# Moving the later token thirds, near and gate units of a projection into the recurrent stage of a decoder layer

## The chip, the cores and the metric

One Trainium2 chip; the program runs on all 8 of its cores at once, each with its own tokens. The time is the device time of the slowest core in microseconds. Engines in this text: TensorE (PE in the profile, PEld its weight loads), VectorE (DVE), ScalarE (ACT), GpSimd (POOL) and SyncE (SP), which issues nearly all DMAs.

## The reference

One layer of a hybrid decoder, for a prompt of 1024 tokens and 8 samples of 4 tokens:

```python
f = _swiglu(_rmsnorm(h, ffn1_pre_g), ffn1_wg, ffn1_wu, ffn1_wd)
h = h + 0.5 * _rmsnorm(f, ffn1_post_g)
u = _rmsnorm(h, mix_pre_g)
c_q, c_kv, k_pe, rw, gates = jnp.split(u @ w_in, IN_SPLITS, axis=-1)
...
o_lat = attend(q_lat, q_pe, c_kv, k_pe)
o_a = jnp.einsum("bshr,rhv->bshv", o_lat, lw["w_uv"]).reshape(b, s, MLA_HEADS * V_DIM) @ lw["w_oa"]
xr = rw + (prev - rw) * rwkv_mu
o_b, wkv_new = _rwkv7(xr, wkv0, lw)
...
mix = jax.nn.sigmoid(g_a) * o_a + jax.nn.sigmoid(g_b) * o_b
h = h + _rmsnorm(mix @ w_out, mix_post_g)
...
```

Here o_a is latent attention (prompt: causal; sample: over a paged cache), and `_rwkv7` goes token by token: S = S w + (S a) b + v k, y = S r. A second feed-forward block of the same form and a gated per-layer embedding follow. The model width is 1024, the feed-forward width 2816. The projection w_in gives 14 units of 128 channels for the recurrent part (rw), 16 for the gates, 3 for c_q, 2 for c_kv and 1 for k_pe. Attention reads c_kv and k_pe, the recurrence reads rw; neither needs the other. The gates, c_q and the recurrence's r and output gate are needed for a core's own tokens only.

## The kernel before

Each core computes keys and the recurrence for all tokens up to its own, and the rest for its own 128 tokens and its 4 sample tokens. Its columns are T = 1032 tokens in three blocks ("thirds") of TB = 344; the own tokens lie at 896 to 1027 in the last block. All is 32-bit. A wide product is made of three matmuls on split operands (`mm3`, lines 96 to 100: weight high x input high, weight high x input low, weight low x input high); the split of a weight unit (128 x 1024) is one copy on ScalarE (high) and one subtraction on VectorE (low, line 439 in the handover). A narrow product (132 or 134 columns) is a plain matmul on unsplit weights, shown as two records.

The stages follow each other, each a block with a barrier at its end: first feed-forward block with handover and projection (`ffn_phase`), latent projections, prompt attention, sample attention, the recurrent stage (`rwkv_phase`), the tail.

**Handover and projection.** `Handover` (from line 276) turns the feed-forward output, 24 pieces m (8 chunks of channels x 3 thirds), into h and into the split, scaled input u of the projection: VectorE scales piece m (line 383), GpSimd adds the residual (390), ScalarE makes the high part (396), VectorE the low part of m - 6 (403). `InputTail` (line 500) then runs 12 full units, all three thirds each, on split operands in two triple banks, and 8 near units for the last 134 tokens only, on plain operands (`NearUnits`). Results times the norm's factor go to SBUF (c_q, c_kv, k_pe, lines 553 to 569) or through two slots to DRAM (`proj`).

**Recurrent stage.** The tokens are cut into tiles of 128: tile 0 is the sample's 4 tokens, tiles 1 to 8 the prompt. A planner (`RwkvSchedule`, line 1989) writes one list of jobs; each engine runs its own jobs of it in the list's order. In step i the list holds, merged evenly: the preparation of tile i + 1 (kinds "diff" to "bt", mostly VectorE and ScalarE, TensorE for "wa" and "norm"), the solution of tile i (products of keys, transposes "turn", and five levels "off"/"grow" of a triangular inverse, made of 32x32 and 32x64 matmuls, lines 2724, 2732, 2747), and the chain of tile i - 1 (two times rowv, row, sv, u, state, through which the state goes from chunk to chunk). The next step's first product, "prodb" (2704), waits for "bt" (VectorE, 2540). The 16 gate units, 8 chunks each, are spread between the jobs (`add_gates`, 2008); a unit's sum lies in one fixed bank, and ScalarE empties it (2391) before the next unit begins. SP loads a tile (1925) once VectorE has mixed an earlier one, with two or three weight units after it (2826). Inputs, masks and small constants of the stage are loaded and partly mixed during sample attention (`early.sp_loads`, `pool_mix`, `act_gates`); the stage starts with clearing and copying masks (2450 to 2460).

**Tail.** Merging: 8 units from oa and ob into four banks (2933); VectorE multiplies with the gates' sigmoid (3055), which ScalarE makes at the stage's start (3005). Then output product, second feed-forward block, embedding; weights come through a ring of 12 units.

Of the kernel before, what the change touches and what calls it, by code (L numbers as in the profile page):

```python
# [43 lines left out]
N_IN = 20  # L44

KEPT_FULL = [U_CKV, U_CKV + 1, U_KPE]
FULL_UNITS = KEPT_FULL + [U_RW + u for u in (4, 5, 6, 7, 8, 9, 10, 11, 12)]
KEPT_NEAR = [U_CQ, U_CQ + 1, U_CQ + 2]
NEAR_UNITS = KEPT_NEAR + [U_RW + u for u in (0, 1, 2, 3, 13)]
IN_ORDER = FULL_UNITS + NEAR_UNITS  # L50

N_MASKS = 8
# [145 lines left out]
class WideBuffers:  # L198


    def __init__(self, nc, ctx, name):
# [5 lines left out]
        self.rb = sb("rb", [P, T])  # L207
# [56 lines left out]
def act_hi(act, x, g, hi, c, hi_ready):  # L264

    act.activation(hi[:, c, :], x[:, c, :], ACT.Copy, scale=g[:, c:c + 1]).then_inc(hi_ready, 1)


def dve_lo(dve, x, g, hi, lo, c, hi_ready, lo_ready):

    dve.wait_ge(hi_ready, c + 1)
    dve.scalar_tensor_tensor(out=lo[:, c, :], in0=x[:, c, :], scalar=g[:, c:c + 1], in1=hi[:, c, :],  # L272
                             op0=ALU.mult, op1=ALU.subtract).then_inc(lo_ready, 1)


class Handover:
# [8 lines left out]
    def __init__(self, nc, ctx, name, env, x, buf, u_hi, u_lo, g_next, old, g_col, coef, res, h_out, stored):  # L285
        self.env, self.x, self.u_hi, self.u_lo, self.g_next = env, x, u_hi, u_lo, g_next
# [106 lines left out]
    def act_hi(self, act, m):  # L393
        d, t = self.place(m)
        act.wait_ge(self.old_added, m + 1)
        act.activation(self.u_hi[:, d, t], self.x[:, d, t], ACT.Copy, scale=self.g_next[:, d:d + 1])\
            .then_inc(self.hi_ready, 1)
        self.act_square(act, 1, m)

    def dve_lo(self, dve, m):  # L400
        d, t = self.place(m)
        dve.wait_ge(self.hi_ready, m + 1)
        dve.scalar_tensor_tensor(out=self.u_lo[:, d, t], in0=self.x[:, d, t], scalar=self.g_next[:, d:d + 1],
                                 in1=self.u_hi[:, d, t], op0=ALU.mult, op1=ALU.subtract).then_inc(self.lo_ready, 1)


class NextUnits:
# [4 lines left out]
    def __init__(self, nc, ctx, name, src, raw, w_hi, w_lo, loaded, hi_done, lo_done, down_tile):  # L412
        self.src, self.raw, self.hi, self.lo = src, raw, w_hi, w_lo
# [5 lines left out]

    def load(self, sp, i):  # L420
        if i > 0:
            sp.wait_ge(self.lo_done, self.before - 2 if i == 1 else self.before if i == 2 else self.before + i - 2)
        sp.dma_start(self.raw[:, self.RAW[i % 3], 0:KC * P], self.src(i)).then_inc(self.loaded[self.RAW[i % 3]], 16)

    def split_hi(self, act, i):
# [3 lines left out]
        elif 2 <= i < 4:  # L429
            act.wait_ge(self.down_tile, self.tiles)  # L430
        elif i >= 4:
            act.wait_ge(self.used, i + 1)
        act.activation(self.hi[:, self.SPLIT[i % 4], :], self.raw[:, self.RAW[i % 3], 0:KC * P], ACT.Copy)\
            .then_inc(self.hi_done, 1)

    def split_lo(self, dve, i):
        dve.wait_ge(self.hi_done, self.before + i + 1)
        slot = self.SPLIT[i % 4]
        dve.tensor_tensor(self.lo[:, slot, :], self.raw[:, self.RAW[i % 3], 0:KC * P], self.hi[:, slot, :],
# [5 lines left out]
    def mm(self, pe, out, i, c, x_hi, x_lo, t):  # L445
        slot, w = self.SPLIT[i % 4], slice(c * P, (c + 1) * P)
        return mm3(pe, out, self.hi[:, slot, w], self.lo[:, slot, w], x_hi[:, c, t], x_lo[:, c, t], c == 0, c == KC - 1)


class NearUnits:  # L450

    RAW = 6

    def __init__(self, nc, ctx, name, src, units, u_hi, u_lo, scaled):
        self.src, self.units, self.u_hi, self.u_lo, self.scaled = src, units, u_hi, u_lo, scaled
        self.raw = ctx.enter_context(nc.sbuf_tensor(f"{name}_raw", [P, self.RAW, KC * P], F32))
        self.u = ctx.enter_context(nc.sbuf_tensor(f"{name}_u", [P, KC, LIVE - NEAR_AT], F32))
        self.loaded = [ctx.enter_context(nc.semaphore(f"{name}_loaded{r}")) for r in range(self.RAW)]  # L460
        self.joined = ctx.enter_context(nc.semaphore(f"{name}_joined"))

    def place(self, n):
        m = n - len(FULL_UNITS)
        return m % self.RAW, m // self.RAW

    def load(self, sp, n):
        r, turn = self.place(n)
        if turn:

            sp.wait_ge(self.units.used, 5 + n - self.RAW)
        else:

            sp.wait_ge(self.units.down_tile, self.units.tiles)
        sp.dma_start(self.raw[:, r, :], self.src(n)).then_inc(self.loaded[r], 16)

    def pool_join(self, pool, hand):

        pool.wait_ge(self.units.down_tile, self.units.tiles)
        pool.wait_ge(hand.lo_ready, hand.POS)  # L480
        pool.tensor_tensor(self.u[:, :, :], self.u_hi[:, :, NEAR_AT:LIVE], self.u_lo[:, :, NEAR_AT:LIVE],
                           ALU.add).then_inc(self.joined, 1)

        pool.wait_ge(self.joined, 1)
        pool.wait_ge(hand.rb_ready[1], NTB)
        rb = hand.rb[:, OWN_AT:LIVE].rearrange("p (a t) -> p a t", a=1).broadcast_to([P, KC, W])
        pool.tensor_tensor(self.scaled[:, :, :], self.u[:, :, OWN_AT - NEAR_AT:], rb, ALU.mult).then_inc(self.joined, 1)
        pool.wait_ge(self.joined, 2)

    def ready(self, pe, n):  # L490
        r, turn = self.place(n)
        pe.wait_ge(self.joined, 1)
        pe.wait_ge(self.loaded[r], 16 * (turn + 1))

    def mm(self, pe, out, n, c):
        return pe.matmul(out, self.raw[:, self.place(n)[0], c * P:(c + 1) * P], self.u[:, c, :],
                         start=c == 0, stop=c == KC - 1)


class InputTail:  # L500


    RING = 2

    def __init__(self, w_units, proj, near_u, out_stored):
        self.w_units, self.proj, self.near_u, self.out_stored = w_units, proj, near_u, out_stored
        kept = KEPT_FULL + KEPT_NEAR
        self.kept = [u in kept for u in IN_ORDER]

        self.ring_no = [sum(not k for k in self.kept[:n]) for n in range(N_IN)]  # L510
        self.slots = [self.RING + kept.index(u) if k else self.ring_no[n] % self.RING
                      for n, (u, k) in enumerate(zip(IN_ORDER, self.kept))]
        self.stores = [sum(not k and self.ring_no[n] % self.RING == r for n, k in enumerate(self.kept))
                       for r in range(self.RING)]

    def columns(self, n):
        return slice(0, T) if n < len(FULL_UNITS) else slice(NEAR_AT, LIVE)

    def src(self, i):
        return self.w_units[IN_ORDER[i]]  # L520

    def enter(self, nc, ctx, hand, units, near, ps, psd):
        self.hand, self.units, self.near, self.ps, self.psd = hand, units, near, ps, psd
        self.out = hand.x
# [2807 lines left out]
```

## Time and profile before

| | us |
|---|---|
| median of 3 runs | 1734.18 |
| lowest run | 1733.05 |
| the profiled execution, its own time | 1727.33 |
| its span on the slowest core | 1725.5 |
| spans of the 8 cores | 1707.4 to 1725.5 |
| busy: TensorE | 1593.0 |
| busy: VectorE | 665.4 |
| busy: ScalarE | 389.0 |
| busy: GpSimd | 103.5 |

Busy times are sums over the span. TensorE's are of modelled ends: its matmuls overlap, so the distance from one start to the next says more than a matmul's own length, and a busy TensorE can run at either of two clocks. The granted clock stands beside it as a share of full speed.

### The profile page before, as it was taken

How to read it: one execution, taken by the hardware profiler on the slowest of the kernel's cores; microseconds unless marked ns; L12 is line 12 of the kernel's file. 1: busy time of each engine (PE TensorE's matmuls, PEld its weight loads, DVE VectorE, ACT ScalarE, POOL GpSimd, SP SyncE). 2: the span in 40 equal slices, each digit the busy share in tenths (PEclk: the TensorE clock that was granted, in tenths of full speed). 3: DMA queues.
4: the chain of work that ended last, by engine and by line, in shares of the span. 5: the costliest groups of instructions: out<-in, count | busy, mean ns of one | idle time of the engine just before them, and what ended most of it. 6: DMA issues, size and time to landing. Idle time of an engine off the chain costs nothing. (4 is left out here: it accounts for less than half of the span.)

```text
span 1725.5 us, 37555 instructions; the slowest of 8 cores (1707.4 to 1725.5 us)
## 1 busy us (share of the span) xinstructions
PE 1593.0 (92%) x17068; PEld 1468.8 (85%) x17068; DVE 665.4 (39%) x1172; ACT 389.0 (23%) x695; POOL 103.5 (6%) x110
## 2 busy tenths in 40 slices
PE   7999999999999999998999887957998989879996
PEld 5899999999999999986999646736777777779995
DVE  3334525535335345269421333535433444221003
ACT  5211111111111111126200133433323322121003
POOL 0000000000000000005100013211001011000000
PEclk9999999999999999999999889956667678789998
DMA  5211111111112111213222506440111100165880
GB/s 152 73 38 37 50 62 37 49 33 66 37 38 70 42 38 49 75 61 81 80 91 83 142 15 218 106 150 27 40 40 40 40 28 28 45 212 198 292 291 13
DMA packets 60142, 140.92 MB, mean 82 GB/s; under 512 B 14728, under 2 KB 29232, under 8 KB 59696
## 3 DMA queue, kind: packets, MB, share of 16 engines
q1 hardware_dynamic: 57680, 129.09, 23.5%
q0 software_dynamic: 2304, 9.44, 1.7%
q8 instruction: 135, 2.21, 0.5%
q14 instruction: 23, 0.19, 0.0%
HBM read 131.85 MB, written 6.64 MB: 80 GB/s over the span
## 5 line engine op out<-in xcount | busy, mean ns | idle before, releaser
L98 PE MATMUL f_psg<-f_u_hi,f_w_hi 128*128 128x344 f32 x672 | 219.5, 327 | 19.5 <-DVE f_u_lo L272 12.3
L98 PE MATMUL f_psu<-f_u_hi,f_w_hi 128*128 128x344 f32 x672 | 216.3, 322 | 0.0
L100 PE MATMUL f_psg<-f_u_hi,f_w_lo 128*128 128x344 f32 x672 | 216.1, 322 | 0.0
L99 PE MATMUL f_psg<-f_u_lo,f_w_hi 128*128 128x344 f32 x672 | 216.1, 322 | 0.0
L99 PE MATMUL f_psu<-f_u_lo,f_w_hi 128*128 128x344 f32 x672 | 216.0, 321 | 0.0
L100 PE MATMUL f_psu<-f_u_hi,f_w_lo 128*128 128x344 f32 x672 | 216.0, 321 | 0.0
L98 PE MATMUL f_psd<-f_hid_hi,f_w_hi 128*128 128x344 f32 x528 | 171.1, 324 | 2.2 <-DVE f_w_lo L738 1.5
L99 PE MATMUL f_psd<-f_hid_lo,f_w_hi 128*128 128x344 f32 x528 | 169.2, 320 | 0.0
L100 PE MATMUL f_psd<-f_hid_hi,f_w_lo 128*128 128x344 f32 x528 | 169.2, 320 | 0.0
L722 ACT ACTIVATE f_w_hi<-f_raw 128x1024 fp32r<-128x1024 f32 x65 | 67.6, 1054 | 395.7 <-PE f_psg L100 146.1
L98 PEld LDWEIGHTS f_psg<-f_u_hi,f_w_hi 128*128 128x128 f32 x672 | 127.3, 189 | 29.6 <-issue 16.0
L907 DVE TENSOR_TENSOR c_x<-c_x,f_psd 128x344 f32<-128x344 f32 x240 | 122.7, 512 | 63.8 <-PE f_psd L100 63.2
L726 DVE TENSOR_TENSOR f_w_lo<-f_raw,f_w_hi 128x1024 fp32r<-128x1024 f32 x55 | 66.5, 1224 | 178.8 <-ACT f_w_hi L722 178.8
L99 PEld LDWEIGHTS f_psg<-f_u_lo,f_w_hi 128*128 128x128 f32 x672 | 127.5, 190 | 0.2
L98 PEld LDWEIGHTS f_psu<-f_u_hi,f_w_hi 128*128 128x128 f32 x672 | 127.2, 189 | 0.5 <-issue 0.5
L100 PEld LDWEIGHTS f_psg<-f_u_hi,f_w_lo 128*128 128x128 f32 x672 | 127.5, 190 | 0.0
L100 PEld LDWEIGHTS f_psu<-f_u_hi,f_w_lo 128*128 128x128 f32 x672 | 127.5, 190 | 0.0
L99 PEld LDWEIGHTS f_psu<-f_u_lo,f_w_hi 128*128 128x128 f32 x672 | 127.3, 189 | 0.0
L98 PEld LDWEIGHTS f_psd<-f_hid_hi,f_w_hi 128*128 128x128 f32 x528 | 99.3, 188 | 6.7 <-DVE c_x L907 2.2
L99 PEld LDWEIGHTS f_psd<-f_hid_lo,f_w_hi 128*128 128x128 f32 x528 | 99.5, 189 | 0.2
L100 PEld LDWEIGHTS f_psd<-f_hid_hi,f_w_lo 128*128 128x128 f32 x528 | 99.3, 188 | 0.0
L2971 PE MATMUL tl_psw<-tl_u,ws_raw 128*128 128x132 f32 x704 | 84.4, 279 | 2.8 <-DVE tl_u L3078 2.8
(415 smaller groups left out, 2224.2 us busy)
## 6 DMA issues: line engine op xcount, KB each, us to landing
ws_raw<-in_tail_units SPq DMA_DIRECT2D x92, 512.0 KB, 5.0
f_raw<-in_ffn_gu SPq DMA_DIRECT2D x44, 512.0 KB, 4.4
f_raw<-in_ffn_d SPq DMA_DIRECT2D x22, 512.0 KB, 4.3
ws_raw<-in_w_in_units SPq DMA_DIRECT2D x16, 512.0 KB, 9.7
f_raw<-in_w_in_units SPq DMA_DIRECT2D x12, 512.0 KB, 4.2
proj<-c_x SPq DMA_DIRECT2D x9, 516.0 KB, 2.9
c_x<-in_x SPq DMA_DIRECT2D x8, 516.0 KB, 10.3
c_old<-in_x SPq DMA_DIRECT2D x12, 344.0 KB, 3.6
```

Source lines behind the costliest of these rows:

```text
L98: pe.matmul(out, w_hi, x_hi, start=start, stop=False)
L99: pe.matmul(out, w_hi, x_lo, start=False, stop=False)
L100: return pe.matmul(out, w_lo, x_hi, start=False, stop=stop)
L722: act.activation(w_hi[:, slot, :], raw[:, slot, :], ACT.Copy).then_inc(hi_done, 1)
L726: dve.tensor_tensor(w_lo[:, u % 3, :], raw[:, u % 3, :], w_hi[:, u % 3, :], ALU.subtract).then_inc(lo_done, 1)
L907: dve.tensor_tensor(a, a, ps_d[:, n % 2, 0:TB], ALU.add).then_inc(added, 1)
L2971: mm = pe.matmul(ps_w[:, 2 * (n % 2) + a, 0:W], stream.block(unit, c), u[:, c, :], start=c == 0, stop=c == KC - 1)
```

## The change

The order of the stages becomes: feed-forward block with handover and the first third of the projection; recurrent stage; latent projections; prompt attention; sample attention; tail.

- `FirstUnits`/`InputTail`: only tokens 0 to 343 are projected before the recurrent stage, for 12 units, in four banks, one third at a time. u is kept as `first` (this third) and `later` (the two others, `Columns`), and GpSimd makes a plain, normed copy of u for the near tokens.
- `FillUnits`: the rest, 48 unit parts, runs in the recurrent stage: 18 split thirds of recurrent units, 5 near recurrent units, 6 split thirds of c_kv and k_pe, 3 near c_q units, 16 gate units. Weights are loaded once more for each part into three slots; split in halves on ScalarE and VectorE; all parts share one bank. VectorE evacuates split parts, ScalarE near ones; every part is stored to DRAM, gates too.
- `RwkvSchedule`: the sample tile moves from first to seventh place. `add_fill` gives step i the parts up to SHARES[i] and deals their chunks, by assumed costs, over all TensorE jobs of the step. `add_loads` writes SP's stores and loads into the same list. Tile inputs come through two slots instead of three, and a tile that reaches into a later third waits for its stores to land.
- Mixing of the lora inputs moves from sample attention into the job list; masks come by small DMAs issued in the feed-forward stage. Small buffers are shared or moved; sample tile and last tile have their own.
- Latent projections read c_q, c_kv and k_pe back from DRAM; the tail loads the gates (1056 KB) before h. The tail's weight ring starts in sample attention and holds no gate weights.

```diff
+FIRST_UNITS = [U_RW + 12] + [U_RW + u for u in range(4, 12)] + [U_CKV, U_CKV + 1, U_KPE]
...
 class InputTail:
+    def evac(self, dve, n):
+        dve.wait_ge(self.units.used, n + 1)
...
+        dve.tensor_tensor(self.hand.x[:, n % 3, 0:TB], self.banks[n % 4][:, 0:TB], self.hand.rb[:, 0:TB], ALU.mult)\
+            .then_inc(self.unit_out, 1)
+    def pe_unit(self, pe, n, after):
+        self.units.ready(pe, n)
+        if n < 4:
+            pe.wait_ge(self.hand.rb_ready[0], n - 1)
+        wait(pe, self.unit_out, n - 3)
+        for c in range(KC):
+            mm = self.units.mm(pe, self.banks[n % 4][:, 0:TB], n, c, self.hand.u)
...
                     hand.dve_lo(dve, m - 6)
...
-                    if m == 15:
-                        nexts.split_lo(dve, 2)
-                    if m == 18:
-                        nexts.split_lo(dve, 3)
-                    if m == 14:
+                    if m == 17:
                         hand.dve_diagonal(dve, 1, 0)
-                    if m == 22:
+                    if m in (14, 15, 18, 21, 24, 27, 29):
+                        nexts.split_lo(dve, {14: 2, 15: 3, 18: 4, 21: 5, 24: 6, 27: 7, 29: 8}[m])
+                    if m in (21, 22, 23, 25, 28):
+                        tail.evac(dve, {21: 0, 22: 1, 23: 2, 25: 3, 28: 4}[m])
+                    if m == 26:
                         hand.dve_diagonal(dve, 1, 1)
...
+class FillUnits:
...
+        rw = [U_RW + 12] + [U_RW + NPAIR + k for k in range(2 * NPAIR)]
+        self.units = [(k, 1) for k in rw] + [(k, 2) for k in rw] + [(U_RW + k, 0) for k in (0, 1, 2, 3, 13)]
+        self.units += [(k, b) for b in (1, 2) for k in (U_CKV, U_CKV + 1, U_KPE)] + [(U_CQ + k, 0) for k in range(3)]
+        self.units += [(U_GATE + k, 0) for k in range(N_GATE)]
...
+    def mm(self, pe, bank, n, c):
+        unit, b = self.units[n]
+        if c == 0:
+            if self.split[n]:
+                pe.wait_ge(self.lo_done, 2 * self.splits[n])
+            else:
+                self.landed(pe, n)
+                pe.wait_ge(self.near_ready, 2)
+            wait(pe, self.out_done, n)
...
+    SHARES = (4, 10.5, 13, 16, 19.5, 25, 27.5, 30, 36, 42, 47, 48)
+    FILL_TIME = {True: 0.475, False: 0.23}
+    def add_fill(self, steps):
+        done, waiting = 0.0, []
+        for i, step in enumerate(steps):
+            upto = self.SHARES[i]
...
+            places = [m for m, job in enumerate(step) if job[0] in self.BY_ACT + self.BY_DVE + self.BY_NONE]
+            cost = [self.FILL_TIME[self.fill.split[n]] for n, _ in work]
+            total, sofar, at = sum(cost), 0.0, {}
+            for x, w in zip(cost, work):
+                at.setdefault(places[int(sofar / total * len(places))], []).append(w)
+                sofar += x
+            for m, job in enumerate(step):
+                if m in at:
+                    self.jobs += waiting
+                    waiting = []
+                    for n, c in at[m]:
+                        if c == 0:
+                            self.jobs += waiting
+                            waiting = []
+                        self.jobs.append(("f_mm", n, c))
+                        if n + 1 < self.fill.n and n > 0 and self.fill.split[n + 1] and c in (0, 1, 3, 4):
+                            self.jobs.append((("f_hi", "f_lo")[c > 2], n + 1, c % 3))
+                        if c == KC - 1:
+                            waiting = [("f_out", n, 0)]
+                self.jobs.append(job)
...
+            sp.dma_start(gates[:, :, :, :], gates_dram.rearrange("p (a c) t -> p a c t", a=2)).then_inc(gates_in, 16)
             sp.dma_start(h[:, :, :], h1_dram).then_inc(h_in, 16)
...
+            act.wait_ge(gates_in, 16)
             act.activation(gates[:, :, :, :], gates[:, :, :, :], ACT.Sigmoid).then_inc(gates_sig, 1)
```

## Rows read from the trace of the kernel before

**Rows 1.** The page's slices, 43 us each: TensorE's granted clock in tenths.

```profile
PEclk9999999999999999999999889956667678789998
```

**Rows 2.** Stage windows: busy us (instructions) by engine, granted clock, DMA share, GB/s.

```profile
core 0: us, PE busy (x) PEld busy (x) DVE busy (x) ACT busy (x) POOL busy (x), PEclk, DMA share, GB/s
855.00:961.50 106.50, 106.49 (x712) 106.29 (x710) 19.97 (x22) 5.31 (x5) 0.00 (x0) 1.00 0.30 102
961.50:1135.00 173.50, 146.64 (x1052) 98.82 (x1052) 70.42 (x132) 61.48 (x119) 29.63 (x39) 0.88 0.38 106
1209.00:1490.00 281.00, 256.61 (x7014) 216.61 (x7005) 111.30 (x247) 78.69 (x172) 26.74 (x21) 0.72 0.12 37
1490.00:1514.60 24.60, 17.32 (x290) 13.62 (x290) 7.01 (x14) 3.23 (x7) 0.00 (x0) 0.85 0.12 33
```

**Rows 3.** TensorE's waits, 1135 to 1515: waiting line, releaser: total us, times, longest.

```profile
PE rw_ps L2704 <- DVE rw_bt L2540: 10.8, 7, 2.0
PE rw_ps L2661 <- DVE rw_step L2460: 8.1, 1, 8.1
PE rw_ps L2732 <- issue: 7.8, 7, 2.6
PE rw_ps L2644 <- ACT c_gates L2391: 4.8, 4, 1.4
...
PE rw_ps L2724 <- issue: 4.2, 5, 1.7
```

**Rows 4.** Windows of 5 us inside one step, columns as in rows 2.

```profile
1310.00:1315.00 5.00, 2.36 (x98) 1.90 (x102) 2.27 (x7) 2.81 (x5) 2.41 (x1) 1.00 0.59 193
1315.00:1320.00 5.00, 5.00 (x165) 4.10 (x166) 1.27 (x3) 1.81 (x4) 0.00 (x0) 0.55 0.01 3
...
1335.00:1340.00 5.00, 5.00 (x155) 4.74 (x148) 3.64 (x9) 1.41 (x3) 0.72 (x1) 0.90 0.01 3
```

**Rows 5.** VectorE's timeline in the projection: start, us, what [idle before <- releaser].

```profile
946.86 1.23 DVE L565 TENSOR_TENSOR c_x<-f_psu,n_rb 128x1032 f32<-128x1032 f32 x1 [10.10 <-PE f_psu L100]
...
959.70 0.30 DVE L569 TENSOR_TENSOR c_x<-f_psg,n_rb 128x134 f32<-128x134 f32 x1 [1.53 <-PE f_psg L496]
961.53 0.30 DVE L569 TENSOR_TENSOR c_x<-f_psu,n_rb 128x134 f32<-128x134 f32 x1 [1.54 <-PE f_psu L496]
```

**Rows 6.** VectorE's timeline in the handover.

```profile
807.91 1.21 DVE L439 TENSOR_TENSOR f_w_lo<-f_raw,f_w_hi 128x1024 fp32r<-128x1024 f32 x1
...
818.37 1.23 DVE L383 SCALAR_TENSOR_TENSOR c_x<-c_x,f1h_gain,n_rb 128x344 f32<-128x344 f32 x1
...
820.01 1.23 DVE L383 SCALAR_TENSOR_TENSOR c_x<-c_x,f1h_gain,n_rb 128x344 f32<-128x344 f32 x1
...
827.38 0.50 DVE L553 TENSOR_TENSOR c_x<-f_psg,n_rb 128x344 f32<-128x344 f32 x1
```

**Rows 7.** TensorE's timeline in the recurrent stage, at full clock.

```profile
1301.24 0.49 PE L2644 MATMUL rw_ps<-c_near_u,ws_raw 128*128 128x132 f32 x2
1301.66 0.73 PE L2724 MATMUL rw_ps<-rw_xx,rw_prod_b 32*32 32x16 f32 x64
```

**Rows 8.** The same at half clock.

```profile
1317.32 0.81 PE L2644 MATMUL rw_ps<-c_near_u,ws_raw 128*128 128x132 f32 x2
1318.05 1.05 PE L2724 MATMUL rw_ps<-rw_xx,rw_prod_b 32*32 32x16 f32 x64
```

**Rows 9.** The chain that ended last, in order of time (start, us): eight dense plain chunks.

```profile
1569.95 1.80 PE tl_psf L2958 x16
```

**Rows 10.** TensorE's timeline: a step's first lora product, then its first with bt.

```profile
1150.54 2.08 PE L2661 MATMUL rw_ps<-ri_lw,ri_lora 64*128 64x256 f32 x8
...
1171.54 1.97 PE L2704 MATMUL rw_ps<-rw_at,rw_bt 64*64 64x64 f32 x32 [1.96 <-DVE rw_bt L2540]
```

**Rows 11.** The page's DMA issues: queue, KB each, median us to landing.

```profile
tl_h<-h SPq DMA_DIRECT2D x1, 528.0 KB, 5.4
```

**Rows 12.** ScalarE's timeline at the start of the tail.

```profile
1515.95 1.96 ACT L3005 ACTIVATE c_gates<-c_gates 128x2112 f32<-128x2112 f32 x1
```

More of the change, by code:

```diff
@@ L443, in ready, with mm @@
         pe.wait_ge(self.lo_done, self.before + i + 1)
-    def mm(self, pe, out, i, c, x_hi, x_lo, t):
+    def mm(self, pe, out, i, c, u):
         slot, w = self.SPLIT[i % 4], slice(c * P, (c + 1) * P)
[L447 to L497, printed above, removed]
@@ L594, in ffn_phase @@
+def ffn_phase(nc, env, name, constants, x, g_col, wgu, wd, buf, x_src, later, raw, w_later, then):
     NS = NF // 2
@@ L997, in _ @@
                 hand.pool_add(pool, m)
-            near.pool_join(pool, hand)
+            tail.pool_join(pool)
         @block.tensor
@@ L1615, in _ @@
                 sp.dma_start(dst, src).then_inc(consts_in, 16)
-            early.sp_loads(sp)
+            for n in range(NG):
+                group_landed(sp, n)
+            for n in range(RING_UNITS):
+                stream.load(sp, n)
         @block.gpsimd
@@ new lines, in tiles, with smp, own, size @@
+    @property
+    def tiles(self):
+        return [t for t in range(self.TILES) if t != self.S]
+    @classmethod
+    def smp(cls, t):
+        return t == cls.S
+    @classmethod
+    def own(cls, t):
+        return t in (cls.S, cls.TILES - 1)
+    @classmethod
+    def size(cls, t):
+        return DEC_SEQ if cls.smp(t) else P
+    @classmethod
+    def block(cls, t):
+        return DEC_SEQ if cls.smp(t) else CHUNK
+    @classmethod
+    def blocks(cls, t):
+        return 1 if cls.smp(t) else 2
@@ L2351, in _ @@
                 m = NPAIR * size(t)
-                if kind == "sq":
+                if kind == "f_hi":
+                    fill.hi(act, t, a)
+                elif kind == "f_out" and not fill.split[t]:
+                    fill.out(act, ps[:, plan.FILL_BANK, :], t)
+                elif kind == "tanh":
+                    act.wait_ge(w_mixed, sum(plan.first(q) for q in range(t + 1)))
+                    x = raw_w(t)[2][0:64, :]
+                    act.activation(x, x, ACT.Tanh).then_inc(w_tanh, 1)
+                elif kind == "sigg":
+                    act.wait_ge(g_mixed, 2)
+                    act.activation(lg, lg, ACT.Sigmoid).then_inc(g_done, 1)
+                elif kind == "sq":
                     act.wait_ge(kk_done, t + 1)
@@ L2639, in _ @@
                 bank = ps[:, first, :]
-                if kind == "own_gate":
-                    if a == 0:
-                        stream.ready(pe, t)
-                        wait(pe, gate_out, t)
-                    mm = pe.matmul(bank[:, 0:W], stream.block(t, a), near_u[:, a, :], start=a == 0, stop=a == KC - 1)
-                    if a == KC - 1:
-                        mm.then_inc(stream.used, 1)
+                if kind == "f_mm":
+                    fill.mm(pe, bank, t, a)
                     continue
```

1149 lines of the change are left out of this document (640 added, 509 removed).

## The prediction

> **What bounds the kernel now.** I read the page's forty slices first, then stage windows, then TensorE's waits, then single instructions. The slices show where TensorE's granted clock leaves full speed: a long run of 9s through the first feed-forward block and the projection, 5 to 9 in slices 26 to 35, which are the recurrent stage, and 9s again in the tail [rows 1]. The stage windows give the sizes [rows 2]. The projection from 855 to 961.5 us keeps TensorE busy for 106.49 of 106.5 us at clock 1.00: it is pure matmul time, and what is taken out of it comes off the path one for one. The steady part of the recurrent stage, 1209 to 1490 us, is seven steps of 40.1 us. TensorE is busy for 256.61 of 281 us there, but at a mean clock of 0.72. The two levels are 2.4 GHz (1.00) and 1.2 GHz (0.50), so 0.72 means half speed for 56% of that time. The stage is thus no empty hole: its reserve lies in the clock, and in few real waits.
>
> Those waits are in [rows 3]: 10.8 us in 7 pieces where a step's first product waits for VectorE's bt, 8.1 us of set-up at the stage's start, 7.8 + 4.2 us in which TensorE's own issue stands still in the middle of 32x32 matmuls, and 4.8 us for 16 evacuations of the gates' bank. The clock rows show what goes with them [rows 4]: from 1310 to 1315 us TensorE does 2.36 us of work beside a DMA share of 0.59, in the next window the clock is at 0.55, and it is back at 0.90 only in 1335 to 1340 us, when the next step's wide products run. This pattern is there in nearly every step.
>
> *One rule against a row.* The Trainium skill (Runtime: NRT & Kernel Launch, Instruction fetch mechanics) holds instruction fetch to be hidden behind the issue of instructions. Here the issue stalls stand right behind bursts of weight loads, 12.0 us in all [rows 3]; that they are fetches is my reading. By the rule the 12 us I carry for them below would be 0 and the forecast 12 us lower; by the row they stay.
>
> **Part 1: the projection, -104 us.** Removed are 24 split thirds (9 recurrent units and 3 latent units, two later token thirds each) and 8 near units. VectorE, which only waits for TensorE here, evacuates a full unit every 10.10 + 1.23 = 11.33 us, for three thirds, so a third 3.78 us; a near unit every 961.53 - 959.70 = 1.83 us [rows 5]. 24 x 3.78 + 8 x 1.83 = 90.7 + 14.6 = 105.3 us. What stays, 12 thirds of 3.78 us, now needs a weight split of 1.21 us and an evacuation of 0.50 us from VectorE for each 3.78 us of TensorE, while VectorE is still busy without a gap with the handover [rows 6]. Place of the bound: unit 4 needs a bank, so evac 0, which stands in the loop at m = 21. Before, m = 21 began at 818.4, and a piece takes 1.64 us (818.37 to 820.01, the first piece alone); two more splits, its own tile (1.6) and the evacuation bring evac 0 to about 823. Eight units of 3.78 us from there end at 853; with the norm's sums and a short stretch of half clock after the wait, 857. That is 961.5 - 857 = 104 us saved. Bounds: 12 x 3.78 us from 794 without any wait gives 839 (122 saved); each of the 8 units later by another 1.21 us split gives 867 (95 saved).
>
> **Part 2: the recurrent stage, +77 us.** Work by kinds, at full clock. Small work of a step: 40.1 us, less 24.4 / 7 = 3.5 us not busy [rows 2], less 16 gate chunks. A gate chunk among small jobs holds TensorE 0.42 us at full clock [rows 7] (start to start) and 0.73 us at half [rows 8]; mixed at 56% half, 16 take 9.5 us. That leaves 27.1 us at mixed clock. 64 small matmuls go from 0.73 to 1.05 us, the gate from 0.42 to 0.73: factors 1.44 and 1.74, I take 1.6, so 27.1 / (0.44 + 0.56 x 1.6) = 20.3 us a step. Eight tiles and about 10 us for the sample tile and own-token extras: 172 us. Fill: 24 x 3.78 = 90.7; 8 near units 14.6; 16 gate units, which were there before, at their dense price of 1.80 us a unit [rows 9], 28.8. Sum 134 us. Insertion: the gate chunk's 0.42 against 1.80 / 8 = 0.225 us dense says that a chunk stuck between small jobs costs 0.20 more. 384 chunks share about 215 places (28 TensorE jobs in a full step, fewer in the first, last and sample steps). For a split chunk of 344 columns nothing is shown; bounds 0 and 0.20, I take 0.15 over all: 32 us. Work at full clock: 172 + 134 + 32 = 338 us.
>
> Waits afterwards: 3 us at the start (the 8.1 us of set-up go: masks are now copied by DMA, presets come later); 7.5 us in the first real tile's preparation (now 21.0 us lie between its first lora product and the first product with bt [rows 10]; that product comes after some 5 us of fill and 1 of start, so bt is there at 27 us, while TensorE has 15.1 us of fill and about 4.4 of its own); 12 us for bt as now (the wait stands behind a step's last TensorE job, where no fill can cover it); 12 us of issue; 7 us in the last steps (24.60 - 17.32 there now [rows 2]). The fill has one bank: chunk 0 of each unit waits for the unit before to be evacuated. The row is 4.8 us for 16, 0.3 each; evacuations of split units move to VectorE, 0.50 us each behind its queue, so 0.4: 19 us for 48. Sum 60 us. VectorE is busy for 111 of 281 us [rows 2]; 24 splits and evacuations add 41 us over the stage and don't make it the bound. More stores, and SP's waits for them before it loads a tile, run a step ahead and are costed at nothing.
>
> Clock: with the share f of the work done at half speed, and a factor of 1.65 (between 1.44 of the small work and 2 of the clocks), the work takes 338 / (1 - 0.39 f). Fill makes the stretches between stalls denser, but stalls that come before each fall now remain. I take f = 0.38, between 0.1 and the present 0.56: 397 us. Stage 397 + 60 = 457 us against 1514.6 - 1135 = 379.6: +77 us.
>
> **Part 3: the tail, +6 us.** The gates come back from DRAM: 1056 KB where h, 528 KB, took 5.4 us to land [rows 11]; about 7 us. The sigmoid of 1.96 us follows, where it ran at once before [rows 12]. TensorE has four banks, 4.3 us of merging, before it needs the first product with a gate, so it stands some 5 us; +1 for the last store that the stage now waits for. Attention and its projection, 173.5 us, move behind the stage unchanged; the twelve weight units for the tail load under the sample attention.
>
> **Sum.** -104 + 77 + 6 = -21 us on the profiled span of 1725.5 us: 1704.5. The execution's own time was 1727.3 us and the median 1734.2, 8.7 above the span, so I forecast 1713 us, 1.2% faster. About 2% is what a measurement of this kernel can tell from no change.
>
> **Rivals.**
>
> A, *the clock stays up*. If the fill keeps TensorE at full clock nearly throughout, f = 0.1: the work takes 352, the stage 412, +32; total -66 us, 1668 us. For it: the 5-us windows without a stall stay at 1.00 once there [rows 4], and the fill makes them denser. Against it: the bt wait and the issue stalls remain. By the Trainium skill (TensorE: Matmul & The Clock Gate, Part 1) throttling is the default and activity releases it, which would favour A.
>
> B, *the half-clock share rises*, the case on the other side. Place: the 32x32 solve of each step, where chunks are dealt one by one between small jobs and one fall of the clock lasts to the step's end. f = 0.7: work 465, stage 525, +145; total +47, 1781 us. It decides from where the stage costs 35 us more than the projection saves, 379.6 + 104 - 6 + 35 = 512 us, f = 0.65; break-even is f = 0.49. For it: even 0.56 is the present state, gates included. Against: more wide work than now.
>
> C, *the single bank*. If VectorE reaches each evacuation 1.5 us late, because it stands behind a small job's output and a preparation op, 48 x 1.5 = 72 instead of 19 us: total +32, 1766 us. For it: the longest present gate wait is 1.4 us. Against: only 4 of 16 show any.
>
> D, *the first part gives little*: the handover's VectorE order delays each unit, 857 becomes 872; total -6, 1728 us.
>
> **How the numbers follow.** Forecast 0.45, A 0.27, B 0.11, C 0.10, D 0.07. Faster by over 2% (under 1699.5): A and a little of the forecast (f under 0.3), 0.32. Slower by over 2% (over 1768.9): B and half of C, 0.16. Within: 0.52. The range leaves out the better half of A's tail and the worse half of B: 1662 to 1778. The forecast's own range, f from 0.3 to 0.45, with the first part's bounds, is 1690 to 1740.
>
> **What would show it.** Part 1: TensorE's last first-third matmul near 857 us, and a wait of several us before unit 4. Part 2: split fill matmuls 0.16 us apart at clock 1.00 and about 0.29 to 0.31 at 0.50; the stage's windows with a mean clock near 0.80; 0.55 or less is B, 0.93 or more is A. C shows as TensorE waits of over 50 us for the fill's evacuation. Part 3: a wait of about 5 us in the merge before its third unit. I would be wrong if small work, which I got as a remainder, hides waits that the fill covers (the stage then is shorter at the same clock), or if an engine's order of jobs makes them longer.

## The result, and the profile after

The changed kernel takes 1782.4 us (median of 4 runs, 1777.4 at best) beside 1737.0 us before (median of 4): ratio 1.026, 95% interval [1.020, 1.032], so it is slower. The forecast was 1713 us, and 1662 to 1778 for the range.

Its profiled execution took 1778.1 us, with a span of 1776.3 us on core 2, the slowest; before it was 1725.5 us on core 0. The cores differ by up to 25 us in one stage (163.4 to 188.8 us in the attention after), so stages are compared as means of all eight. They are read from TensorE's timelines, each from the end of the last product of the stage before to the end of its own last product (the forecast's stage ran to the first product of the tail, 379.6 us before on core 0, so it took in some 5 us that the table counts to the stage behind):

| us, mean of 8 cores | before | after | difference | forecast |
|---|---|---|---|---|
| up to the end of the projection (before the recurrent stage) | 960.0 | 857.9 | -102.1 | -104 |
| recurrent stage | 373.9 | 505.9 | +132.0 | +77 |
| latent projections and attention | 169.3 | 175.4 | +6.1 | 0 |
| tail | 215.1 | 214.5 | -0.6 | +6 |
| sum (mean span) | 1718.4 | 1753.7 | +35.4 | -21 |

The two slowest cores lie further apart, +50.8 us, because the cores spread more after the change: core 2 needs 512 us for the stage and 188.8 for the attention, core 5 501.8 and 163.4.

The page's clock line over the forty slices, which answers to [rows 1]:

```profile
PEclk9999999999999999998989897777778886988998
```

The run of 9s ends with slice 18, where it lasted to slice 22 before. The recurrent stage is slices 20 to 31: 8s and 9s in turn, then 7s from slice 25 on, where the stage before had 5s and 6s. The stage windows of core 2 (recurrent stage, attention, tail; columns as in [rows 2]):

```profile
860.80:1372.90 512.10, 444.63 (x9214) 369.39 (x9214) 193.60 (x437) 143.58 (x306) 44.72 (x58) 0.82 0.26 77
1372.90:1561.70 188.80, 153.57 (x1052) 103.63 (x1052) 71.65 (x134) 61.87 (x120) 20.67 (x28) 0.83 0.33 112
1561.70:1776.30 214.60, 187.41 (x1553) 185.53 (x1552) 34.32 (x74) 33.05 (x98) 0.00 (x0) 0.92 0.61 207
```

The stage runs at a mean clock of 0.82, about the 0.80 that the forecast carried, and still TensorE is busy for 444.6 us where the forecast had 397. TensorE's waits in that stage, which answer to [rows 3] (waiting line, releaser: us, times, longest):

```profile
PE rw_ps L90 <- DVE c_x L2036: 31.4, 20, 6.9
PE rw_ps L2017 <- ACT c_x L2038: 9.6, 13, 2.3
PE rw_ps L90 <- PEq L73: 8.1, 1, 8.1
PE rw_ps L2915 <- issue: 4.3, 2, 3.3
PE rw_ps L2017 <- DVE c_x L2036: 4.2, 2, 2.3
PE rw_ps L2923 <- issue: 3.5, 5, 1.0
...
PE rw_ps L2894 <- DVE rw_bt L2740: 1.5, 1, 1.5
```

L90 and L2017 are first matmuls of fill units, split and near; L2036 and L2038 are the evacuations that empty the fill's one bank. 31.4 + 9.6 + 4.2 = 45.2 us of waits belong to that bank, where the gates' bank had 4.8 before. The waits for bt have gone from 10.8 to 1.5 us; e1 and e8 below show that the bank's own waits cover them, since they come back with those gone. Why a unit waits so long can be seen in the longest of them. TensorE's timeline, the last product ahead of it and the next one, first of the next unit:

```profile
893.97 1.02 PE L2871 MATMUL rw_ps<-rw_kk,c_block_ones 128*128 128x512 f32 x2
901.93 0.63 PE L90 MATMUL rw_ps<-c_later,c_w 128*128 128x344 f32 x1 [6.93 <-DVE c_x L2036]
```

and VectorE's at the same time:

```profile
895.03 0.69 DVE L2771 TENSOR_SCALAR rw_kk<-rw_ps 128x512 f32<-128x512 f32 x1 [4.43 <-PE rw_ps L2871]
895.64 1.13 DVE L2658 SCALAR_TENSOR_TENSOR rw_v<-rw_v,c_x 128x128 f32<-128x128 f32 x4
896.68 0.69 DVE L2702 SCALAR_TENSOR_TENSOR rw_gate<-rw_a_in,c_x 128x512 f32<-128x512 f32 x1
...
900.67 0.68 DVE L2740 TENSOR_TENSOR rw_bt<-rw_a_in,rw_cum 128x512 f32<-128x512 f32 x1
901.27 0.51 DVE L2036 TENSOR_TENSOR c_x<-rw_ps,c_rb 128x344 f32<-128x344 f32 x1
```

The unit was complete at 894, but its evacuation (901.27, 0.51 us) stands in VectorE's list behind nine groups of operations of a tile's preparation. An evacuation of 0.5 us became a wait of 6.9 us.

**The stage by kinds.** In the table "hold" is the time from the start of one group of TensorE's timeline to the start of the next, less the idle time in front of the next, summed over the stage and split by the granted clock; mean of 8 cores. Two parts of the waits have columns of their own: "bank" are those for the evacuation of the fill's bank (of the gates' bank in the first row), "issue" those in which TensorE waits for no semaphore. Ratios and the times in this table are from executions in which neither half of the chip's cores was slowed against the other (one for e9, two each for e7 and e8), each with the kernel before on the same chip; stages and waits are from one profiled execution, and those of e1 and e11, the same code, differ by 4.4 us in the stage.

| kernel | hold at full | at half (share) | waits | of them bank / issue | stage | time / before |
|---|---|---|---|---|---|---|
| before | 138.2 | 183.6 (0.57) | 52.2 | 4.8 / 12.7 | 373.9 | |
| changed | 285.7 | 152.3 (0.35) | 67.9 | 45.2 / 9.3 | 505.9 | 1778.1 / 1734.2 |
| e1 two banks | 310.1 | 105.0 (0.25) | 37.2 | 0 / 14.9 | 452.3 | 1716.9 / 1733.1 |
| e11 the same again | 316.5 | 94.1 (0.23) | 37.4 | 0 / 15.2 | 447.9 | 1714.2 / 1732.2 |
| e4 dense units, one bank | 251.9 | 156.2 (0.38) | 114.7 | 55.0 / 24.7 | 522.7 | 1785.9 / 1733.1 |
| e5 dense units, two banks | 268.5 | 121.2 (0.31) | 63.6 | 0 / 23.7 | 453.3 | 1720.2 / 1747.7 |
| e8 evacuation at once, one bank | 295.5 | 135.8 (0.31) | 48.5 | 13.8 / 13.9 | 479.8 | 1748.3 / 1747.7 |
| e2 one matmul for three | 184.7 | 220.6 (0.54) | 73.3 | 47.8 / 8.8 | 478.5 | 1744.4 / 1733.1 |
| e3 hardly any fill products | 95.3 | 230.2 (0.71) | 105.7 | 51.3 / 18.8 | 431.3 | 1697.9 / 1733.1 |
| e9 e3 with two banks | 113.2 | 199.6 (0.64) | 85.7 | 0 / 30.0 | 398.5 | 1662.1 / 1732.2 |
| e6 two banks, tiny loads | 324.7 | 78.5 (0.19) | 32.6 | 0 / 10.3 | 435.9 | 1703.0 / 1747.7 |
| e7 two banks, paced loads | 303.8 | 115.6 (0.28) | 43.7 | 0 / 14.3 | 463.1 | 1728.0 / 1747.7 |
| e10 two banks, pairs | 308.6 | 85.8 (0.22) | 43.0 | 0 / 17.3 | 437.4 | 1700.9 / 1732.2 |
| e12 two banks, fours | 295.7 | 86.5 (0.23) | 52.6 | 0 / 18.6 | 434.9 | 1706.2 / 1737.5 |

### The profile page after: what moved, and what is told of

Same layout as the page of the kernel before. It is cut to its first block and busy times, and to the rows that moved or that the text cites. A ratio compares the mean times of both kernels' runs of the same rounds, so it can differ in the third digit from the quotient of the medians.

```text
span 1776.3 us, 37899 instructions; the slowest of 8 cores (1733.4 to 1776.3 us)
## 1 busy us (share of the span) xinstructions
PE 1617.6 (91%) x17068; PEld 1466.6 (83%) x17068; DVE 695.1 (39%) x1235; ACT 426.1 (24%) x769; POOL 100.2 (6%) x116
## 5 line engine op out<-in xcount | busy, mean ns | idle before, releaser
L90 PE MATMUL rw_ps<-c_later,c_w 128*128 128x344 f32 x192 | 84.8, 442 | 39.6 <-DVE c_x L2036 31.4
L90 PE MATMUL f_psg<-c_later,f_w 128*128 128x344 f32 x352 | 112.7, 320 | 0.0
L92 PE MATMUL f_psg<-c_later,f_w 128*128 128x344 f32 x352 | 112.6, 320 | 0.0
L91 PE MATMUL f_psg<-c_later,f_w 128*128 128x344 f32 x352 | 112.5, 320 | 0.0
L2017 PE MATMUL rw_ps<-c_near_u,c_raw 128*128 128x132 f32 (+1 forms) x384 | 87.5, 358 | 14.0 <-ACT c_x L2038 9.6
L90 PE MATMUL f_psd<-f_hid_hi,f_w 128*128 128x344 f32 x288 | 93.4, 324 | 2.2 <-DVE f_w L725 1.5
L92 PE MATMUL f_psd<-f_hid_hi,f_w 128*128 128x344 f32 x288 | 92.2, 320 | 0.0
L91 PE MATMUL f_psd<-f_hid_lo,f_w 128*128 128x344 f32 x288 | 91.8, 319 | 0.0
L3162 PE MATMUL tl_psw<-tl_u,ws_raw 128*128 128x132 f32 x704 | 85.4, 281 | 2.8 <-DVE tl_u L3270 2.8
L3162 PEld LDWEIGHTS tl_psw<-tl_u,ws_raw 128*128 128x128 f32 x704 | 83.5, 195 | 3.1 <-DVE tl_u L3270 3.1
L2017 PEld LDWEIGHTS rw_ps<-c_near_u,c_raw 128*128 128x128 f32 x384 | 64.8, 234 | 24.9 <-issue 19.7
L90 PEld LDWEIGHTS rw_ps<-c_later,c_w 128*128 128x128 f32 x192 | 40.9, 213 | 52.1 <-issue 46.2
L90 PE MATMUL f_psd<-f_hid_hi,c_w 128*128 128x344 f32 x240 | 77.5, 323 | 0.0
L91 PE MATMUL f_psd<-f_hid_lo,c_w 128*128 128x344 f32 x240 | 76.7, 319 | 0.0
L92 PE MATMUL f_psd<-f_hid_hi,c_w 128*128 128x344 f32 x240 | 76.5, 319 | 0.0
L90 PE MATMUL f_psg<-f_u,f_w 128*128 128x344 f32 x176 | 58.2, 331 | 15.7 <-DVE c_later L283 13.2
L91 PE MATMUL rw_ps<-c_later,c_w 128*128 128x344 f32 x192 | 68.8, 358 | 0.0
```

The costliest lines, as they stand in the source:

```text
L90: pe.matmul(out, w_hi, x_hi, start=start, stop=False)
L91: pe.matmul(out, w_hi, x_lo, start=False, stop=False)
L92: return pe.matmul(out, w_lo, x_hi, start=False, stop=stop)
L2017: mm = pe.matmul(bank[:, 0:x.shape[1]], self.raw[:, self.RAW[n % 3], w], x, start=c == 0, stop=c == KC - 1)
L3162: mm = pe.matmul(ps_w[:, 2 * (n % 2) + a, 0:W], stream.block(unit, c), u[:, c, :], start=c == 0, stop=c == KC - 1)
```

## Experiments

**e1, two banks for the fill.** The product "u" moves into the bank of "row"; it can only start when that has been read, so nothing new waits, and a bank comes free:

```diff
-    ROW_BANK, U_BANK, STATE_BANK, FILL_BANK = range(4)
+    ROW_BANK, U_BANK, STATE_BANK, FILL_BANKS = 0, 0, 2, (1, 3)
...
-            wait(pe, self.out_done, n)
+            wait(pe, self.out_done, n - 1)
...
+        if n and self.split[n] != self.split[n - 1]:
+            eng.wait_ge(self.out_done, n)
```

> Edit of the changed kernel: the fill alternates between two banks (the product 'u' shares the bank of 'row', which is free when it runs), so chunk 0 of a unit waits for the evacuation of the unit before the last one. Nothing is left out. Changed kernel: the recurrent stage takes 505.9 us in the mean of the cores, and TensorE waits 31.4 + 4.2 + 9.6 = 45 us in it for the fill's evacuations. Theory 'the single bank is a true cost': these waits fall under 10 us, and the stage is 35 us shorter or more (clock falls that follow such waits go too), 1782 becomes 1735 to 1750. Rival 'the waits are slack of an engine chain': TensorE waits elsewhere (for bt, or inside the solve), the stage is less than 12 us shorter, 1770 or more.

Ratio to the kernel before 0.991 [0.988, 0.994], and with the same code again in e11 0.988 [0.983, 0.992]. The stage is 53.6 us shorter than in the changed kernel. Its window and waits on core 2:

```profile
857.90:1316.00 458.10, 419.33 (x9215) 351.59 (x9214) 193.42 (x437) 143.27 (x306) 44.97 (x58) 0.86 0.29 86
```

```profile
PE rw_ps L90 <- PEq L73: 10.4, 1, 10.4
PE rw_ps L2898 <- DVE rw_bt L2744: 9.5, 6, 4.6
PE rw_ps L2927 <- issue: 6.4, 6, 2.0
PE rw_ps L2919 <- issue: 5.2, 3, 2.7
```

No wait for an evacuation is left. Of the 53.6 us, 45.2 are bank waits less 14.5 that come up elsewhere (bt 9.0 where it was 1.2, issue 14.9 for 9.3), 30.7 net; the other 22.9 are hold: the half-clock share falls from 0.35 to 0.25. The bank cost its waits, and through the clock more than other waits then took back. The theory held for the stage (35 us or more); its time of 1735 to 1750 us was too high.

> The kernel with two banks once more, the same code, to have it beside the next edit on one chip and with a narrower interval. If its gain is real: ratio to the kernel before 0.985 to 0.995, stage 452 us within 8. If it was the chip or the run: ratio over 1.0.

**e8, the evacuation right behind the last chunk**, one bank:

```diff
-                            waiting = [("f_out", n, 0)]
+                            self.jobs.append(("f_out", n, 0))
```

> Edit of the changed kernel, single bank kept: a unit's evacuation stands in the engines' lists right behind its last chunk, not ahead of the next chunk that is dealt. Nothing is left out. With two banks the stage was 452.3 us where the changed kernel has 505.9, and the trace shows VectorE busy with eight operations of a tile's preparation (6 us) while a finished unit waits for it. Theory 'the place in VectorE's list is what makes the single bank dear': the 45 us of waits for the bank fall to 25 or less, stage 470 to 485, 1745 to 1762. Rival 'VectorE, made to wait for the last chunk, is late for the recurrence instead': waits for bt and for the solve grow by as much, stage 500 or more, 1775 or more.

Stage 479.8 us: -26.1 by moving 48 entries of the engines' lists. The waits on core 3 that belong to the bank:

```profile
PE rw_ps L90 <- DVE c_x L2036: 9.4, 9, 2.3
...
PE rw_ps L2894 <- DVE rw_bt L2740: 8.0, 5, 4.5
PE rw_ps L2017 <- ACT c_x L2038: 3.7, 9, 0.5
```

31.4 became 9.4, and all waits for the bank 13.8 us in the mean of the cores, from 45.2: the place in VectorE's list made most of the wait, and half of what the bank cost is to be had without a second one. The theory held, for the stage and for the time. Bt waits return here too (8.0 on this core), as in e1: they had been hidden under the bank's.

**e3, hardly any fill products.** A split chunk is one matmul, and chunks 1 to 6 of each unit are left out (`if 0 < c < KC - 1: return`), so the fill's results are not the reference's.

> Edit of the changed kernel: TensorE issues only the first and the last chunk of each fill unit, and one matmul in place of three for a split chunk, so that 96 of 960 matmuls of the fill are left; loads, splits, evacuations and stores all stay. Fill results are therefore not those of the reference. It shows the stage without the fill's TensorE work. In the changed kernel the fill holds TensorE for 217 us on the core profiled (137 split, 80 near). Theory 'TensorE is the bound and costs add up': 217 less 20 for those left, stage 506 - 197 = 309 us, 1782 becomes 1585. Rival 'the fill hides waits': without it waits of the recurrence stand open and the clock is half as long again as now; stage 350 us or more, 1626 or more; the fill's true price is then under 156 us.

**e9, the same with two banks.**

> The kernel with two banks, in which TensorE again issues only the first and last chunk of a fill unit, one matmul for a split one (fill results are not the reference's). With one bank the same cut left a stage of 431.3 us: 51 us of waits for the bank, and small work of the recurrence at half clock for 71% of the busy time. Theory 'VectorE's and ScalarE's chain sets a floor, the clock takes what the fill gives up': bank waits go, others take part of their place, small work stays near 272 us, stage 375 to 395. The fill's products then cost 57 to 77 us net where they hold TensorE for 200. Rival 'the single bank was all that kept this stage long': stage 360 or less.

Stage 431.3 and 398.5 us. In e3 the theory of a plain sum (309 us) fell; in e9 the first theory came close (375 to 395), and the rival's 360 or less fell. My 20 us for the matmuls left was too low: they hold TensorE for 53.0 us, each being alone between other work. The fill's hold thus went from 213.1 us (135.3 split, 77.8 near) to 53.0, by 160, and the stage by 74.6. The window of the slowest core of e3, and of e9:

```profile
858.50:1293.20 434.70, 323.84 (x8398) 269.18 (x8398) 194.49 (x437) 142.24 (x306) 44.85 (x58) 0.65 0.30 91
```

```profile
860.30:1260.30 400.00, 312.52 (x8398) 261.73 (x8398) 193.32 (x437) 142.57 (x306) 45.32 (x58) 0.69 0.33 98
```

The granted clock falls to 0.65: with few wide products left the recurrence's small work takes 272.6 us where it takes 225.0 in the changed kernel, and the waits grow by 37.8. That is 85.4 us of the 160 given back (48 + 38), a little more by the clock than by the waits. With two banks, from e1 to e9, the fill's hold falls by 150.6 (199.6 to 49.0), the stage by 53.8: products that hold TensorE for 150 us cost 54 net. But even this nearly empty fill leaves 398.5 us, 25 more than the stage before with its 16 gate units in it: TensorE holds 9 us less and waits 33.5 us more (85.7 for 52.2), of which 17 are issue. That the recurrence's own chain sets this floor is not shown: the splits and evacuations of the fill still run, and VectorE is busy for 193 us of the stage, where it was for 154 us of the stage before.

**e2, one matmul of three.**

> Edit of the changed kernel: a split chunk of the fill is one matmul in place of three (the products with the low parts are left out, so the fill's results are less exact); all else stays. 384 matmuls of 344 columns go. Theory 'each matmul costs its place': mean hold in the changed kernel 137 us / 576 = 238 ns, so 384 cost 91 us, stage 415 us, 1691 in all. Rival 'insertion is paid once per chunk, the two further matmuls are dense': 384 x 0.157 us at full and 0.29 at half clock, mixed 0.20: 75 us, stage 431, 1707. Third, 'hidden waits come back': less than 60 us, 1722 or more.

The fill's results are less exact here. 384 matmuls fewer shortened the stage by 27.4 us, as the third theory said (less than 60). The split hold fell by 57.7 us (135.3 to 77.6), the small work's rose by 24.7 (225.0 to 249.7), waits by 5.4: the half-clock share went from 0.35 to 0.54.

**e4, e5, e10, e12: how finely to deal.** All chunks of a unit at one place with one bank (e4) and two (e5), then two chunks (e10) and four (e12) at a place. The edit for pairs, against the kernel with two banks:

```diff
-                at.setdefault(places[int(sofar / total * len(places))], []).append(w)
+                if w[1] % 2 == 0 or not at:
+                    place = places[int(sofar / total * len(places))]
+                at.setdefault(place, []).append(w)
```

> Edit of the changed kernel: all eight chunks of a fill unit (or the eight that a step has of it) are put at one place between TensorE's jobs, not spread over them; the bank stays single. Nothing is left out. Theory 'insertion costs': in the changed kernel a split matmul of the fill holds TensorE 203 ns at full clock where 157 is dense, a near one 158 where 112 is dense, 26 + 17 = 43 us over the stage at full clock; that goes, but 48 evacuations now follow each unit at once and stand open when units follow each other: stage 20 to 45 us shorter, 1740 to 1765. Rival 'spread chunks hide waits': the waits of the solve and of bt come back, over 30 us, the stage is as long or longer, 1780 to 1810.

> Two banks as in the run with two banks (stage 452.3 us), and all chunks of a unit at one place as in the run with dense units (single bank: stage 522.7, TensorE waits 114.7 us in it, of these 53 to 55 for the bank, 24.7 issue, 13.4 for the solve's outputs). Nothing is left out. Theory 'spread chunks cover the solve's latencies': the bank's waits go but those of the solve and of issue (some 50 us) stay, stage 465 to 480, 1730 to 1745, slower than two banks with spread chunks. Rival 'dense dealing was only hurt by the single bank': its hold of TensorE, 408 us against 438 in the changed kernel, then counts, stage 440 or less, 1705 or less.

> Two banks, and the fill's chunks dealt in pairs (chunks 0 and 1, 2 and 3, and so on at one place). Nothing is left out. One chunk at a place: TensorE holds 415.1 us, waits 37.2 us, stage 452.3; eight at a place: 389.7 and 63.6, stage 453.3. Theory 'a small group keeps the cover and saves half of the insertion': holds 400 us or less, waits 42 or less, stage 435 to 445, ratio to one chunk at a place 0.990 to 0.997. Rival 'saved hold and lost cover are one exchange at any size': stage 450 to 456, ratio 0.997 to 1.003.

> Two banks, and the fill's chunks dealt in fours. Nothing is left out. Chunks at a place, TensorE's hold, its waits and the stage so far: one 412.9 (mean of two runs), 37.3, 450.1; two 394.4, 43.0, 437.4; eight 389.7, 63.6, 453.3. Theory 'the saving in hold ends early, cover is lost with size': hold 388 to 394, waits 48 to 56, stage 438 to 448, ratio to the kernel before 0.985 to 0.992, not below that of pairs. Rival 'the best lies above two': stage 432 or less, ratio 0.981 or less.

What a lone chunk costs can be read in the changed kernel, TensorE's timeline at full clock:

```profile
1010.17 0.43 PE L90 MATMUL rw_ps<-c_later,c_w 128*128 128x344 f32 x1
1010.43 0.32 PE L91 MATMUL rw_ps<-c_later,c_w 128*128 128x344 f32 x1
1010.59 0.32 PE L92 MATMUL rw_ps<-c_later,c_w 128*128 128x344 f32 x1
1010.84 0.68 PE L2955 MATMUL rw_ps<-rw_s,rw_at 64*64 64x64 f32 x16
```

0.67 us from its start to the next job's, where three dense matmuls take 3.78 / 8 = 0.47: 0.26 after the first matmul and 0.25 after the last, 0.16 between. With two banks the hold goes 415 (one at a place; 411 in e11), 394, 382, 390 us, the waits 37, 43, 53, 64 us. In e5 the latencies that spread chunks covered stand open (its slowest core, 2):

```profile
PE rw_ps L2929 <- issue: 10.0, 8, 3.0
PE rw_ps L2929 <- DVE rw_step L2806: 8.3, 17, 0.6
PE rw_ps L2921 <- issue: 7.7, 6, 1.9
PE rw_ps L2921 <- DVE rw_xx L2760: 5.9, 7, 2.8
PE rw_ps L2944 <- DVE rw_step L2811: 5.3, 8, 0.9
```

One and eight at a place come out alike in the stage (450 and 453 us), two and four lie 13 to 18 us lower: 0.984 [0.979, 0.989] and 0.979 [0.975, 0.984] of the kernel before. The intervals overlap, so which of the two is better is open. Both are faster than the kernel before and than the changed one; whether by 2% of the kernel before is not settled. Nor does the whole time set e5 (1720.2 / 1747.7, also 0.984) apart from the pairs, as its base is two executions on one chip; the order rests on the stages. With one bank dense dealing is worse than spread (e4, 522.7 for 505.9), as the rival there said: the waits of the solve and the chain come back (some 22 us of the 46.8 more), with 15.4 of issue and 9.8 of the bank, and only those for bt stay away. In e5 neither forecast was met (453 lies between 440 and 465). The pairs met theirs but for the waits (43.0 for 42 or less). The fours came out better than the theory (hold 382 for 388 to 394, stage 435 for 438 to 448, ratio below 0.985); of their rival's two bounds only the ratio was reached.

**e6, tiny loads, and e7, paced loads**, both with two banks: units 3 to 47 load 8 KB in place of 512, and four loads of 128 KB in place of one.

> The kernel with two banks, and the weight loads of the fill's units 3 to 47 cut from 512 KB to 8 KB each (16 of 1024 columns; the fill then multiplies with old weights, its results are not those of the reference). Instructions, waits and stores are the same. With two banks TensorE stands 14.9 us in the stage for 'issue' (no semaphore), and 25% of its busy time is at half clock. Theory 'these stalls are the instruction stream waiting behind bursts of weight loads': they fall to 5 us or less, and the clock falls that follow them go too: half-clock share 0.15 or less, stage 410 to 430, 1675 to 1695. Rival 'they come whatever the DMA queues do': 12 us or more, stage 445 or more, 1710 or more.

> The kernel with two banks, and each weight load of the fill cut into four of 128 KB, issued at different places of SyncE's list (behind chunks 2 and 5 of one unit, 0 and 3 of the next, or 7, 1, 3, 5). Nothing is left out. Theory 'length of a burst makes the stalls': issue stalls of 14.9 us fall by half or more, stage 435 to 445, 1697 to 1709, faster than two banks alone (1717). Rival 'any load in flight delays the instruction stream, and four short ones hit more often': issue stalls the same or more, stage 450 to 460.

e6's stage is 435.9 us, 16.4 shorter (14.2 against the mean of e1 and e11), half-clock share 0.19. Its issue waits on core 3:

```profile
PE rw_ps L2928 <- issue: 7.5, 5, 2.6
PE rw_ps L2920 <- issue: 2.9, 3, 1.2
```

10.3 us of 14.9 stay in the mean, so the weight loads make these stalls more frequent (113 on the eight cores in e1, 83 in e6) and are not their cause alone, and both theories miss. The traces show what the rest goes with. They list packets of 16 KB on a DMA queue of their own, "q8 instruction" on the page, some 1.0 us each, and their number in the stage follows TensorE's instructions: 73 a core for the 18428 matmuls and weight loads of e1, 67 for the 16796 of e9. Of e1's 113 issue stalls on the eight cores 112 end 2.2 to 3.1 us after such a packet began, 2.4 in the median; of its 99 other waits 12 do. In e6 it is 82 of 83 stalls. So in all likelihood these are instructions that come late, though no run changed their packets. 94 of the 113 stalls lie in the 32x32 solve (lines 2919 and 2927), where instructions are shortest, and issue grows to 30.0 us in e9, which has few wide products. Pacing the loads did not help: 14.3 us of issue, bt waits 12.5 for 9.0, stage 463.1 us, ratio 0.989 as for e1. The rival, which expected 450 to 460, was right in direction.

## Why the prediction was wrong

*What bounds the kernel, and Part 1: right.* The projection came off the path one for one. Bound and place were as forecast: on core 2 TensorE stands 5.8 us before unit 4 for evacuation 0, which ran at 821.8 (forecast 823), and the last product ends at 857.9 us in the mean (forecast 857). Rival D is refuted.

*Part 2 is the part that failed: 505.9 us where it said 457.* Two of its terms were sized far too low: the small work, taken as a step times a count with 10 us for the rest, and the wait for the single bank, put at 19 us. Its terms against the runs:

- **Small work 172 us at full clock: the largest part of the sum's error.** Measured 149.1 at full + 75.9 / 1.6 at half = 196.5; and it is no effect of the change, since before it was 107.5 + 141.4 / 1.6 = 195.9, and e1, e2, e3 and e9 give 195 to 201. It could have been summed over the whole stage before. I took seven steps at 20.3 us (TensorE's timeline gives 153.0 / 7 = 21.9) and "about 10 us" for what lies outside them beyond one tile; on core 0 it is 195.6 - 153.0 = 42.6, less one step of 21.9: 20.7. +24.
- **Fill 134 + insertion 32 = 166 us.** Measured: split 92.3 + 43.0 / 1.75, near 44.3 + 33.5 / 1.98, 178 us (the divisors are this kernel's holds of a matmul on core 2 at the two clocks, 355 / 203 ns and 313 / 158 ns). The dense prices held; insertion was 44, not 32. A lone split chunk costs 0.20 more, the upper of my two bounds, where I took 0.15. +12.
- **Clock, f = 0.38: the number was right, and partly by luck.** 0.35 of the busy time. It stood beside a bank wait of 19 us, and with the bank's waits at 13.8 us (e8) the share is 0.31, without them (e1) 0.25: the larger wait made up for a fill that keeps the clock up better than forecast. Hold 438 us over 374.6 at full clock is a factor of 1.17, the same as 397 / 338. The two misses above, 36.6 us, became 41.
- **Waits 60 us: 67.9.** The single bank had 19, measured 45.2: I took the present evacuations' 0.3 us and added 0.1 for VectorE's queue, and for split units the wait was 1.6 us a time (31.4 / 20). Start 8.1 for 3. On the other side bt 1.2 for 12, issue 9.3 for 12 (and not 0, as by the rule that was set against the row), and of the 7.5 us of the first preparation and the 7 us of the last steps nothing is left by itself: the wait of 6.9 us shown above stands in that first preparation. A sum that is off by 8 us hides that the largest term was wrong by 26. With its clock the bank cost 53.6 us (e1).

*Part 3: the tail +6, measured -0.6.* The gates' sigmoid did come late, at 1568.3 to 1570.2 on core 2, but TensorE ran the merge's first products at half clock meanwhile and stood only 1.5 us. And the tail no longer follows the recurrence: TensorE's timeline on the slowest core at the first product of the tail, before and after:

```profile
1514.69 2.10 PE L2933 MATMUL tl_psw<-c_oa,ws_raw 128*128 128x132 f32 x8 [4.50 <-PEq L81]
```

```profile
1562.95 2.10 PE L3124 MATMUL tl_psw<-c_oa,ws_raw 128*128 128x132 f32 x8 [1.25 <-PEq L73]
```

In the 4.5 us stood the recurrence's last operations on VectorE, which follow TensorE's last product of the stage. They now stand ahead of the latent projections (on core 2 the last product ends at 1372.9 us, the last of these operations at 1376.4). The first wait there, where 6.2 us stood before on the profiled core:

```profile
PE ma_psn L151 <- DVE mak_total L143: 10.7, 1, 10.7
```

So "attention and its projection move unchanged" failed by 6.1 us. 4.2 of them are waits, 3.6 in the latent projections, where in the mean of the cores the tail's first wait is 3.3 us shorter: about the time that moved with the order of the stages. Reading c_q, c_kv and k_pe back from DRAM has no part in it, since those loads are issued at 1255.8 us on core 2, over 100 us earlier. The other 1.9 us are hold, with more of it at half clock (33.5 us for 29.0).

*The rivals.* C was the nearest: right in mechanism and side, its 72 us of waits were 45, but its price in clock was missing (e1), and it had nothing of the small work. B fell (0.35, not 0.7). A fell for this kernel; only e6 came near it (0.19). The measured time lies 4 us over the range: small work, insertion and the bank's wait were each taken under what they are, and the errors added up on one side.

By the Trainium skill (TensorE: Matmul & The Clock Gate, Part 1) throttling is the default and activity releases it; the half-clock shares agree in order: 0.71 with hardly any fill products, 0.57 before, 0.35 with one bank, 0.25 with two. By the Trainium skill (Perfetto Trace Analysis, Optimizing Tensor Performance, Matmuls) independent groups of matmuls should rotate through different banks, so that one's evacuation lies beside the next one's products; the runs agree, with 53.6 us for 48 units.

## What to carry to other kernels

Work moved into a stage where TensorE is 86% busy is not hidden; it is paid there with insertion, waits and clock, and pays off only if that is less than what it took where it was (here 102 us; the stage grew by 132 with one bank, by 74 to 78 with two, by 61 to 64 with two banks and chunks in pairs or fours). An accumulation that is filled piecewise beside other work wants two banks, or its evacuation at the head of the engine's list: price it by what stands in front of it in that list, not by its own length. Sum a stage's work over the whole stage before the change, not from a step times a count.

## What the runs showed of the hardware that I had not expected

Taking wide work away from TensorE saves about half of its time in this stage. In e3 160 us less hold of the fill gave 74.6: 47.6 went into a lower clock for the small work and 37.8 into waits. In e2 57.7 gave 27.4, with 24.7 lost to the clock and 5.4 to waits. And a short wait has a price beyond itself: 30.7 us fewer waits came with 22.9 us less hold for the same instructions (e1). And nearly all of TensorE's waits without a semaphore end 2.2 to 3.1 us after the start of a 16 KB packet of instructions (112 of 113 in e1).
